# Mamba groups four to seven unrolled on TensorE, output chunks in halves, the group norm moved by a slot, and the sum of keys as a 257th column

**Profiler page.** The page is one execution under the profiler, slowest core; times in us unless marked ns, Lnnn a source line. Parts: engine busy times, 40 slices in busy tenths (PEclk is TensorE's granted clock), DMA queues, the critical chain, the costliest instruction groups (busy, mean ns, idle before and its releaser), DMA issues. The chain is left out here.

```text
span 3175.9 us, 65067 instructions
## 1 busy us (share of the span) xinstructions
PE 3079.1 (97%) x23228; PEld 3019.8 (95%) x23228; DVE 2186.9 (69%) x3616; ACT 1444.4 (45%) x2222; POOL 577.6 (18%) x1144
## 2 busy tenths in 40 slices
PE   7999999999999999998999999998899999999997
PEld 7999999999999999998888988988899999999997
DVE  6666667777547776567888778777677764577754
ACT  5343335444334444444444444444454443444443
POOL 2111112111001111013333333233311100011111
PEclk9999999999999999999999999999999999999998
DMA  6454544444454444454555655655444445544444
GB/s 216 150 193 162 181 171 161 169 160 163 152 177 170 158 168 152 164 195 166 182 191 184 217 179 179 217 180 183 161 165 166 160 156 168 179 159 165 153 164 140
DMA packets 92284, 546.03 MB, mean 172 GB/s; under 512 B 11784, under 2 KB 12624, under 8 KB 45024
## 3 DMA queue, kind: packets, MB, share of 16 engines
q1 hardware_dynamic: 72736, 466.98, 43.4%
q0 software_dynamic: 19392, 76.98, 6.5%
HBM read 510.92 MB, written 32.99 MB: 171 GB/s over the span
## 5 line engine op out<-in xcount | busy, mean ns | idle before, releaser
L431 PE MATMUL ps<-hn_hi,w_hi 128*128 128x288 f32 x4896 | 1466.5, 300 | 27.0 <-DVE w_lo L1122 10.9
L432 PE MATMUL ps<-hn_lo,w_hi 128*128 128x288 f32 x4896 | 1450.8, 296 | 0.0
L433 PE MATMUL ps<-hn_hi,w_lo 128*128 128x288 f32 x4896 | 1446.0, 295 | 0.0
L1122 DVE TENSOR_TENSOR w_lo<-w_raw,w_hi 128x1024 fp32r<-128x1024 f32 x960 | 1125.3, 1183 | 388.5 <-ACT w_hi L752 312.1
L431 PEld LDWEIGHTS ps<-hn_hi,w_hi 128*128 128x128 f32 x4896 | 924.3, 189 | 38.4 <-issue 30.8
L433 PEld LDWEIGHTS ps<-hn_hi,w_lo 128*128 128x128 f32 x4896 | 928.3, 190 | 0.0
L432 PEld LDWEIGHTS ps<-hn_lo,w_hi 128*128 128x128 f32 x4896 | 926.3, 189 | 1.1
L752 ACT ACTIVATE w_hi<-w_raw 128x1024 fp32r<-128x1024 f32 x480 | 507.1, 1056 | 497.8 <-PE ps L433 468.5
L754 ACT ACTIVATE w_hi<-w_raw 128x1024 fp32r<-128x1024 f32 (+1 forms) x480 | 443.9, 925 | 436.9 <-PE ps L433 422.6
L432 PE MATMUL ps<-act_lo,w_hi 128*128 128x288 f32 x1408 | 415.4, 295 | 0.0
L433 PE MATMUL ps<-act_hi,w_lo 128*128 128x288 f32 x1408 | 415.0, 295 | 0.0
(11 more groups left out here) (290 smaller groups left out, 3245.8 us busy)
## 6 DMA issues: line engine op xcount, KB each, us to landing
w_raw<-wf_up_in SPq DMA_DIRECT2D x176, 1024.0 KB, 4.8
w_raw<-wf_down_in SPq DMA_DIRECT2D x128, 704.0 KB, 4.1
w_raw<-wb_in_in SPq DMA_DIRECT2D x80, 1024.0 KB, 4.9
w_raw<-wa_in_in SPq DMA_DIRECT2D x47, 1024.0 KB, 4.8
w_raw<-wb_out_in SPq DMA_DIRECT2D x32, 1024.0 KB, 4.9
w_raw<-wa_out_in SPq DMA_DIRECT2D x16, 1024.0 KB, 4.9
b_sT<-b_sT_in POOLq DMA_DIRECT2D x32, 512.0 KB, 4.9
b_s<-b_s_in POOLq DMA_DIRECT2D x32, 512.0 KB, 4.0
```

The source lines that it names most:

```text
L431: nc.tensor.matmul(out, w_hi[:, s, col], hi[:, t, :], start=first and k == 0, stop=False)
L432: nc.tensor.matmul(out, w_hi[:, s, col], lo[:, t, :], start=False, stop=False)
L433: m = nc.tensor.matmul(out, w_lo[:, s, col], hi[:, t, :], start=False, stop=end)
L1122: TT(w_lo[:, s, cols], w_raw[:, s, cols], w_hi[:, s, cols].bitcast(F32), ALU.subtract).then_inc(w_low, 1)
```

**Starting point.**

| | before |
|---|---|
| median of three runs | 3179.93 us |
| the profiled execution, its own time | 3177.54 us |
| its span in the profile | 3175.9 us |
| TensorE busy | 3079.1 us (97%) |
| VectorE busy | 2186.9 us (69%) |
| ScalarE busy | 1444.4 us (45%) |
| GpSimd busy | 577.6 us (18%) |
| mean granted clock of TensorE | 0.986 |

**Task.**

```python
# mLSTM, new state; kc keys, vc values of the chunk, per head
C_new = decay[..., None, None] * C + jnp.einsum('bhs,bhsd,bhse->bhde', w_state, kc, vc)
n_new = decay[..., None] * n + jnp.einsum('bhs,bhsd->bhd', w_state, kc)   # sum of keys
...
# Mamba-2: 8 groups of 8 heads of 64; scan, then gated norm per group, then the output product
def _gated_group_rmsnorm(y, z, w):
    g = y * jax.nn.silu(z)
    g = g.reshape(y.shape[:-1] + (B_GROUPS, B_DINNER // B_GROUPS))
    g = g * lax.rsqrt(jnp.mean(g * g, axis=-1, keepdims=True) + EPS)
    return g.reshape(y.shape) * w
...
y = _gated_group_rmsnorm(y.reshape(Bn, L, B_DINNER), z.astype(F32), norm_w.astype(F32))
return y.astype(h.dtype) @ w_out, ssm_new, conv_new
```

**Modification.** Five edits. The values of the mLSTM layer get a 257th column of ones, and the sum of keys comes out of the same two matmuls as the new state. On TensorE groups four to seven are written out without a loop. The four tiles of a group norm (`b_norm_tiles`) move from the end of a group to the first slot of the next one, behind that slot's split, take and first mixing step; root and reciprocal (`b_norm_root`) stay. The first output chunk beside groups four and six waits for tiles one by one. Ahead of the last mixing the first four tiles of both halves of an output chunk are multiplied, and ahead of the last norm's tiles those of two output chunks.

```diff
@@ -209,7 +209,7 @@
             a_dec = sb("a_dec", [P, SC], F32, st)
             a_prob = sb("a_prob", [P, SC], F32, st)
             a_kw = sb("a_kw", [P, 3, P], F32, st)
-            a_vt = sb("a_vt", [P, 3, A_DV], F32, st)
+            a_vt = sb("a_vt", [P, 3, A_DV + 1], F32, st)
 
 
             a_k3 = sb("a_k3", [3 * TS, P], F32R, st)
@@ -512,10 +512,8 @@
                 if j == 3:
                     wait(pe, a_htmp, u.plus(1).times(2))
                     wait(pe, a_vmask, u.plus(1))
-                    mm(ps[:, M3, 0:A_DV], a_kw[:, 0, :], a_vt[:, 0, :], True, False)
-                    mm(ps[:, M3, 0:A_DV], a_kw[:, 1, :], a_vt[:, 1, :], False, True)
-                    mm(ps[:, M3, A_DV:A_DV + 1], a_kw[:, 0, :], ones[:, 0:1], True, False)
-                    mm(ps[:, M3, A_DV:A_DV + 1], a_kw[:, 1, :], ones[:, 0:1], False, True)
+                    mm(ps[:, M3, 0:A_DV + 1], a_kw[:, 0, :], a_vt[:, 0, :], True, False)
+                    mm(ps[:, M3, 0:A_DV + 1], a_kw[:, 1, :], a_vt[:, 1, :], False, True)
                     mm(ps[:, M3, A_DV + 1:A_DV + 1 + NB], a_kw[0:TS, 2, :], in_batch[0:TS, :])
                     for n in range(3):
                         mm(ps[:, M0 + n, :], a_k3[:], a_vm[:, 2 * n:2 * n + 2, :]).then_inc(a_cupd, 1)
@@ -699,11 +697,12 @@
                         gemm(c.plus(in_place(j)), 2 + j % 2, hn_hi, hn_lo, range(KT))
                         if j == 1:
                             wait(pe, proj_taken, u.times(10).plus(EA_BIN))
-                            wait(pe, b_glo, u.times(4).plus(-4))
                         if 0 < j < 9:
                             for e in range(2):
                                 wait(pe, res_added, outs.plus(2 * (j - 1) + e - 1))
-                                gemm(c.plus(2 * j), e, *b_out, range(4, 12), at=8 * e, done=e == 1)
+                                gemm(c.plus(2 * j), e, *b_out, range(4, 12), at=8 * e, done=e == 1,
+                                     each=(lambda k: wait(pe, b_glo, u.times(4).plus(-8 + max(k - 3, 0))))
+                                     if j == 1 and e == 0 else None)
                     else:
                         wait(pe, proj_taken, u.times(10).plus(EA_BIN + j - 3))
                         if after is not None and j < 2:
@@ -722,20 +721,36 @@
             b_group(Count(1), 1, Count(C_BIN + 10), Count(0))
             b_group(Count(2), 0, Count(C_BIN + 20), Count(1))
             b_group(Count(3), 1, Count(C_BIN + 30), Count(2))
-            with pe.Fori(0, 2) as i:
-                c, added = Count(C_BIN + 40, (i, C_BTURN)), Count(ED_BIN, (i, KT))
-                b_group(Count(4, (i, 2)), 0, c, Count(3, (i, 2)), outs=added)
-                b_group(Count(5, (i, 2)), 1, c.plus(18), Count(4, (i, 2)), after=added)
-            for j in range(10):
-                if j == 0:
-                    b_mix(Count(7), 1, 0)
+            for i in range(2):
+                c, added = Count(C_BIN + 40 + C_BTURN * i), Count(ED_BIN + KT * i)
+                b_group(Count(4 + 2 * i), 0, c, Count(3 + 2 * i), outs=added)
+                b_group(Count(5 + 2 * i), 1, c.plus(18), Count(4 + 2 * i), after=added)
+            def out_half(c, e, tiles, h, ready=None):
+
+                gemm(c, (N_BIN + 2 * ((c.base - C_BIN) % 2) + e) % 4, *b_out, tiles, h == 0, h == 1, at=8 * e + 4 * h,
+                     done=e == 1 and h == 1, each=ready)
+
+            c, added = Count(C_BIN + 96), Count(ED_BIN + 2 * KT)
+            for e in range(2):
+                wait(pe, res_added, added.plus(e - 3))
+                out_half(c, e, range(4, 8), 0)
+            b_mix(Count(7), 1, 0)
+            for e in range(2):
+                out_half(c, e, range(8, 12), 1, (lambda k: wait(pe, b_glo, 25 + k)) if e == 0 else None)
+            for j in range(1, 10):
                 if j < C_PART:
-                    out_chunk(Count(C_BIN + 96 + j), N_BIN, j, Count(ED_BIN + 2 * KT + 2 * j), *b_out, range(4, 12),
-                              b_glo if j == 0 else None, range(21, 29))
-                if j > 0:
-                    b_mix(Count(7), 1, j)
-            out_part(Count(C_BIN + 104), N_BIN, Count(ED_BIN + 3 * KT), *b_out, [0, 1, 2, 3, 12, 13, 14, 15], b_glo,
-                     [28 + max(k - 3, 0) for k in range(8)])
+                    out_chunk(c.plus(j), N_BIN, j, added.plus(2 * j), *b_out, range(4, 12))
+                b_mix(Count(7), 1, j)
+            c, added = Count(C_BIN + 104), Count(ED_BIN + 3 * KT)
+            for m in range(2):
+                for e in range(2):
+                    wait(pe, res_added, added.plus(2 * m + e - 3))
+                    out_half(c.plus(m), e, range(0, 4), 0)
+            for m in range(2):
+                for e in range(2):
+                    out_half(c.plus(m), e, range(12, 16), 1, (lambda k: wait(pe, b_glo, 29 + k)) if m == e == 0 else None)
+            for m in range(2, C_PART):
+                out_chunk(c.plus(m), N_BIN, m, added.plus(2 * m), *b_out, [0, 1, 2, 3, 12, 13, 14, 15])
             ffn(1, C_F1, N_F1, EA_F1, ED_F1, 3)
             norm(4)
 
@@ -1067,9 +1082,11 @@
                     wait(act, b_yg, n.plus(1))
                     A(b_io[:, p, 2 + k, :], b_io[:, p, 6 + k, :], ACT.Square).then_inc(b_gsq, 1)
 
-            def b_group_norm(u, p):
+            def b_norm_root(u):
                 wait(act, b_gvar, u.plus(1))
                 A(b_r[:], b_r[:], ACT.Sqrt).then_inc(b_groot, 1)
+
+            def b_norm_tiles(u, p):
                 for k in range(4):
                     wait(act, b_gn, u.times(4).plus(k + 1))
                     A(b_out_hi[:, b_place(u, p) + k, :], work[:, k % 2, :], ACT.Copy).then_inc(b_ghi, 1)
@@ -1083,6 +1100,8 @@
                         split(c.plus(2 * j + 2))
                     if mixed is not None and j < 9:
                         b_mix(mixed, 1 - p, j + 1)
+                    if j == 0 and (u.terms or u.base > 1):
+                        b_norm_tiles(u.plus(-2), p)
                     if not (outs and 0 < j < 9):
                         b_tanh_of(u, j)
                     if mixed is None:
@@ -1090,7 +1109,7 @@
                 if mixed is None:
                     gate_columns_b()
                 else:
-                    b_group_norm(mixed, 1 - p)
+                    b_norm_root(mixed)
 
             b_group(Count(0), 0, Count(C_BIN), None)
             b_group(Count(1), 1, Count(C_BIN + 10), Count(0))
@@ -1100,12 +1119,14 @@
                 c = Count(C_BIN + 40, (i, C_BTURN))
                 b_group(Count(4, (i, 2)), 0, c, Count(3, (i, 2)), outs=True)
                 b_group(Count(5, (i, 2)), 1, c.plus(18), Count(4, (i, 2)))
+            b_norm_tiles(Count(6), 0)
             for j in range(10):
                 if j < C_PART:
                     split(Count(C_BIN + 96 + j + 2))
                 if j < 9:
                     b_mix(Count(7), 1, j + 1)
-            b_group_norm(Count(7), 1)
+            b_norm_root(Count(7))
+            b_norm_tiles(Count(7), 1)
             out_part(Count(C_BIN + 104), ED_BIN + 3 * KT, 3 * KT, 3)
             ffn(1, C_F1, EA_F1, ED_F1, 3)
             norm(4)
@@ -1211,6 +1232,7 @@
             own.link(TT(fold[:], fold[:], ident[:, 2 * TS:3 * TS], ALU.add))
             TT(fold[:], fold[:], ident[:, 3 * TS:P], ALU.add)
             TT(a_pick[:], ident[:, 0:8], ident[:, TS:TS + 8], ALU.add).then_inc(picks_ready, 1)
+            V.memset(a_vt[:, :, A_DV:A_DV + 1], 1.0)
             V.memset(a_dec[:], 0.0)
             V.memset(a_two[:].bitcast(F32), 0.0).then_inc(ga_high, 1)
 
@@ -1286,7 +1308,7 @@
 
                     wait(dve, a_v1_tok, u.plus(1))
                     TT(a_k3[2 * TS:3 * TS, :], a_kw[0:TS, 2, :], a_k3[0:TS, :].bitcast(F32), ALU.subtract)
-                    TT(a_v3[TS:2 * TS, :], a_vt[0:TS, 2, :], a_v3[0:TS, :].bitcast(F32), ALU.subtract).then_inc(a_klow, 1)
+                    TT(a_v3[TS:2 * TS, :], a_vt[0:TS, 2, 0:A_DV], a_v3[0:TS, :].bitcast(F32), ALU.subtract).then_inc(a_klow, 1)
                     wait(dve, a_otanh, u.times(2).plus(2))
                     a_link(u, 3, TS_(a_io[:, p, 4:6, :], a_io[:, p, 4:6, :], 0.5, 0.5, ALU.mult, ALU.add))
                 if j == 3:
```

**Effect.** The edit hardly moved the run time (-0.36%).

| | before | after |
|---|---|---|
| median | 3180.16 us (7 runs, 3178.86 to 3181.77) | 3169.59 us (7 runs, 3166.3 to 3171.13) |
| ratio, 95% interval | | 0.9964, 0.9954 to 0.9975 |
| the profiled execution, its own time | 3177.54 us | 3166.3 us |
| its span in the profile | 3175.9 us | 3164.7 us |
| TensorE busy | 3079.1 us | 3078.2 us |

The kernel is faster by 10.6 us by the medians and by 11.4 us by the ratio (interval 8.0 to 14.6 us; forecast 7.5 us).

The account below looks back on a forecast made before the run. The prediction took TensorE to bound the kernel, busy for 3079.1 of 3175.9 us. Its terms, 3.4 + 2.7 + 1.6 + 3.8 - 4 = 7.5 us of gain, gave 3172.4 us, range 3165 to 3178.5 us.

Parts of the forecast that it names:

- Four half products ahead of the last norm: Output product at the last group norm: products done early hide most of the 6.0 us of tile waits; 3.8 us gained.
- The 257th column: Sum of keys in the mLSTM layer: dropping four one-column matmuls a head saves about 0.4 us each, 3.4 us for eight.
- The loop's turn: TensorE's loop, groups four to seven: its 5.75 us issue wait goes, VectorE's late low part takes some back; 2.7 us kept.
- Half products ahead of the last mixing: Before the last mixing: two half products (3.2 us) fill part of 6.71 us idle, back halves still wait for tiles; 1.6 us gained.
- The tiles' new place: Next group's first slot: norm tiles behind the transposes' evictions lengthen decay-weight waits some 1 us in four groups; 4 us lost.

**Why the range held, and which steps of the prediction missed.**

**The main cause.** Most of the gain, 10.6 us by the medians and 11.4 us by the ratio (8.0 to 14.6), comes from two edits, and most of that from one: behind the last group norm TensorE no longer idles between the norm's tiles (0.73 us instead of 4.72 us) and no longer runs the next matmuls at half its clock. With the output product behind the last group norm in halves and the sum of keys as a 257th column, and nothing else, the kernel was 9.9 us faster than before by the ratio (6.0 to 13.4); in the traces the two are 6.5 us and 1.9 to 2.7 us. The product behind the last norm alone gave 6.0 us (2.9 to 9.2), and 6.54 us by its stage in the trace, from the group's mean to the next layer norm's mean. The other three edits together gave 3.8 us (1.0 to 6.7).

**Four half products ahead of the last norm hide most of the waits for its tiles, 3.8 us.** The mechanism was right and the term mis-sized; it measured 6.5 us. The step that failed is that only idle time was counted. In the kernel before, TensorE idles 4.72 us in four pieces around a few products; the granted clock falls to 0.50 (1.2 GHz), and 17 matmuls behind the last tile take 0.24 us each instead of 0.133 us. With useless products in those waits and no other order, the clock around and behind the last tile was 1.00 and the stage was 1.5 to 1.8 us shorter, 2.0 us from the last tile on, although the tiles came no earlier. The 6.5 us are 4.8 us of matmuls done ahead of the last tile and 2.0 us of clock, less 0.25 us by which that tile comes later. The Trainium skill says in "TensorE: Matmul & The Clock Gate", What's actually happening, that the clock halves or not by how busy TensorE has been recently; this case's traces agree, with 0.50 behind the four waits and 1.00 once they are filled.

**The 257th column, 3.4 us.** Right in kind, somewhat too large. The stream shrinks by 0.33 us a head, 2.7 us for eight. The one-column matmuls take 0.43 us out, but the widened ones hold the stream for 0.97 us instead of 0.87 us. Behind the eighth head the traces with the new column are only 1.9 us ahead, as their first head starts 0.7 us later on the mean; why is open.

**The loop's turn: 5.75 us go, 2.7 us stay.** That VectorE would take gain back was right, that about half would stay was not seen. With the loop alone written out the kernel took 3178.65 us against 3179.31 us (ratio 0.9999, 0.9990 to 1.0009; 0.3 us, -2.9 to 3.2). TensorE was 6.9 us ahead in group six's first slot, waited 3.66 us for a low part of weights, made ten microseconds ahead of the one that was expected to hold it up, and then ran at about half clock; one slot later it was 0.3 us ahead. The wait that came back had a clock bill of its own. By the trace the low part was late because VectorE waited 2.91 us for ScalarE, which turned its own loop there with 2.31 us put down to issue; that this turn is the cause was not isolated.

**Half products ahead of the last mixing, 1.6 us.** Not seen. From group mean to group mean that stage takes 82.9 us in the kernel after, 83.6 us with the norm's tiles put back to their old place, 84.4 us with the two large edits undone, and 83.2 to 84.6 us in the traces without these halves. The wait ahead of it shrinks from 6.71 to 2.22 us, but the back halves wait for tiles behind it, and the clock is at 0.50 there until 2181 us, where it was back at 1.00 from 2178 us in the kernel before. That the clock ate this gain is argued from the traces and was not isolated.

**The tiles' new place, 4 us of cost.** Wrong. The waits for the decay weights of the scan grew, by 6.6 us in all, and groups three, five and seven got 0.5 to 0.9 us longer, of which only group five's 0.7 us is outside the spread. But the waits of the transposes ahead of those weights, 5.8 us before, vanished, groups two and four got about 2 us shorter, and with the tiles put back the kernel took 3169.77 us, against 3169.59 us (slower by 1.2 us by the ratios). The step charged the waits that would grow and did not credit those that would shrink, though VectorE's work up to that point was the same, as the prediction itself said.

The sum was 7.5 us and the gain 10.6 us. The two largest misses by their size, 2.7 us too little for the last norm and 4 us too much for the tiles, point the same way; the loop, the first halves and the column, too large by about 5 us together, point the other way, so that the range held is in part luck: errors that cancel. Open stays how the 1 to 4 us of the other three edits are divided.

**What to carry to other kernels.**

When an engine's timeline has a row of short waits close together, read the granted clock of the slices behind them and price the matmuls there by their measured spacing: the gap may not be the whole cost (here 4.0 us of waits gone were worth 6.5 us). Where one engine's wait is removed and the supplier is the slower one, look for the next thing that the supplier delivers; a wait that only changes its name gives nothing. When work is moved in a supplier's queue, write down the waits that shrink beside those that grow.

**What the runs showed of the hardware.**

The turn of a TensorE loop (about 1,700 matmuls a turn) left 5.75 to 6.07 us without a product in every trace that had the loop, and 0.32 to 0.34 us near there in those without it; where ScalarE turns its own loop it showed 2.28 to 2.55 us in the six traces with the norm's tiles at their old place, and 4.70 and 5.07 us in the two with them at the new one. A short loop of TensorE, two output chunks or 96 products a turn, left no gap: behind the last norm's tiles no two matmuls of the kernel before start more than 0.25 us apart. The profile names the long wait at TensorE's turn "issue" in some traces and "w_lo" in others, though the low part for that product was made some 8 us earlier. What takes the time inside a turn no run shows.

With TensorE's clock at 0.50, one 128x288 product of this kernel follows the other every 0.24 us, and at 1.00 every 0.133 us. In the eight traces read here it was low (0.50 to 0.56) behind every wait of 3.66 us and more from 1440 us to the last norm. Behind shorter ones it differed between executions: behind the same wait of 2.69 us in group four's first slots it was 0.50 in two of them and 1.00 in two others, behind 2.70 to 2.72 us in group two it was 0.50 to 0.60, and behind 3.22 us in group three it was 1.00. It was low behind four waits of 2.95, 0.74, 0.72 and 0.31 us with three products between each two, and alike in the two other traces with the same order there; it was not low behind a single wait of 0.73 us. So the price of a wait of some 3 us is not the same in every execution, and that may be part of the spread from trace to trace.
